# Hybrid decoder layer on eight cores: index scores scaled by a power of two, bisection steps as constants

### What does this kernel compute?

```
dots  = einsum("bthd,bsd->bths", q_idx, k_idx) * 64**-0.5
score = einsum("bth,bths->bts", w_idx, relu(dots))      # 4 index heads
score = where(key_pos <= q_pos, score, -inf)
_, idx = top_k(score, 256)                               # for each query
```

### What was edited?

Behind the maximum of a block's scores, each row gets a factor scl that is an exact power of two: the exponent bits of the maximum (bitwise and with 0x7F800000), taken from 0x7E800000. The row's scores are multiplied by it (all columns but the last 128 by a tensor_scalar, the last 128 together with the causal mask by a scalar_tensor_tensor). The row's largest absolute score then lies in one fixed binade, and the width of each halving is a constant of the program: uw = (count >= 255.5) x 2w by a tensor_scalar, thr = (thr - w) + uw by a scalar_tensor_tensor. wtab, thp and M2's instruction in T are gone; two one-column integer instructions a block come into I. The numbers of halvings, of counts and of columns counted are as before.

```diff
--- before.py
+++ after.py
@@ -239,8 +239,8 @@
     ss2, sd2, r2 = sm(2), sm(2), sm(2)
     ss3, sd3, r3 = sm(2), sm(2), sm(2)
     maxS, M2 = sm(2), sm(2)
-    wtab = sm(64).rearrange("p (a b) -> p a b", a=2)
-    thr, thp, cnt, uw, tha, thf = sm(2), sm(2), sm(2), sm(2), sm(2), sm(2)
+    scl = sm(2)
+    thr, cnt, uw, tha, thf = sm(2), sm(2), sm(2), sm(2), sm(2)
     misc = sm(8)
 
     ring = [take(BF16, [128, 2048]) for _ in range(N_RING)]
@@ -365,9 +365,9 @@
         sem("a_kiT"))
     p_xbc, a_xbc, o_halo = sem("p_xbc"), sem("a_xbc"), sem("o_halo")
     p_v, a_v, p_z, a_z = sem("p_v"), sem("a_v"), sem("p_z"), sem("a_z")
-    p_idx, a_relu, v_S, v_max, v_T, v_w, v_cnt, v_uw, v_th, v_thp, v_tf, v_negm = (
-        sem("p_idx"), sem("a_relu"), sem("v_S"), sem("v_max"), sem("v_T"), sem("v_w"), sem("v_cnt"), sem("v_uw"),
-        sem("v_th"), sem("v_thp"), sem("v_tf"), sem("v_negm"))
+    p_idx, a_relu, v_S, v_max, v_T, v_cnt, v_uw, v_th, v_tf, v_negm = (
+        sem("p_idx"), sem("a_relu"), sem("v_S"), sem("v_max"), sem("v_T"), sem("v_cnt"), sem("v_uw"),
+        sem("v_th"), sem("v_tf"), sem("v_negm"))
     p_qk, a_E, p_pv, a_lnS, a_rec, a_osb, o_mixA = (
         sem("p_qk"), sem("a_E"), sem("p_pv"), sem("a_lnS"), sem("a_rec"), sem("a_osb"), sem("o_mixA"))
     o_dtin, a_dt, o_a, p_cs, a_cst, a_ex, o_dte, o_negcs, a_dte, o_ddt = (
@@ -1179,48 +1179,51 @@
                                        in1=pert[:, c:c + wd] if h == 0 else Sc, op0=ALU.mult,
                                        op1=ALU.add).then_inc(v_S, 1)
             if kk == len(units(i)) - 1:
-                Sd = S2[:, a, nn - 128:nn]
+                Sd, tri = S2[:, a, nn - 128:nn], consts[:, CO_NEGTRI:CO_NEGTRI + 128]
                 dve.wait_ge(v_S, 2 * IU[u + 1])
-                if chosen(p):
-                    e.tensor_reduce(out=maxS[:, a:a + 1], in_=S2[:, a, 0:nn], axis=AX.X, op=ALU.max,
+                if not chosen(p):
+                    e.tensor_tensor(out=Sd, in0=Sd, in1=tri, op=ALU.add).then_inc(v_T, 1)
+                else:
+                    q = 2 * (p - p // NPS - 1) + a
+                    m, m2, sc = maxS[:, a:a + 1], M2[:, a:a + 1], scl[:, a:a + 1]
+                    e.tensor_reduce(out=m, in_=S2[:, a, 0:nn], axis=AX.X, op=ALU.max,
                                     apply_absolute_value=True).then_inc(v_max, 1)
-                    dve.wait_ge(v_max, 3 * (p - p // NPS - 1) + a + 1)
-                e.tensor_tensor(out=Sd, in0=Sd, in1=consts[:, CO_NEGTRI:CO_NEGTRI + 128], op=ALU.add).then_inc(v_T, 1)
+                    dve.wait_ge(v_max, 3 * q + 1)
+                    e.tensor_scalar(out=m2.bitcast(I32), in0=m.bitcast(I32), scalar1=0x7F800000, scalar2=None,
+                                    op0=ALU.bitwise_and).then_inc(v_max, 1)
+                    dve.wait_ge(v_max, 3 * q + 2)
+                    e.tensor_scalar(out=sc.bitcast(I32), in0=m2.bitcast(I32), scalar1=-1, scalar2=0x7E800000,
+                                    op0=ALU.mult, op1=ALU.add).then_inc(v_max, 1)
+                    dve.wait_ge(v_max, 3 * q + 3)
+                    e.tensor_scalar(out=S2[:, a, 0:nn - 128], in0=S2[:, a, 0:nn - 128], scalar1=sc, scalar2=None,
+                                    op0=ALU.mult)
+                    e.scalar_tensor_tensor(out=Sd, in0=Sd, scalar=sc, in1=tri, op0=ALU.mult,
+                                           op1=ALU.add).then_inc(v_T, 1)
 
         def stage_T(p):
             i0 = 2 * p % nt
             if chosen(p):
                 q = p - p // NPS - 1
-                dve.wait_ge(v_max, 3 * q + 2)
-                e.tensor_scalar(out=M2.bitcast(I32), in0=maxS.bitcast(I32), scalar1=0x7F800000, scalar2=None,
-                                op0=ALU.bitwise_and).then_inc(v_max, 1)
                 e.memset(thr, 0.0).then_inc(v_th, 1)
-                dve.wait_ge(v_max, 3 * q + 3)
-                for a in range(2):
-                    e.tensor_scalar(out=wtab[:, a, :], in0=consts[:, CO_POW:CO_POW + 32], scalar1=M2[:, a:a + 1],
-                                    scalar2=2.0, op0=ALU.mult, op1=ALU.mult).then_inc(v_w, 1)
-                dve.wait_ge(v_w, 2 * (q + 1))
-                dve.wait_ge(v_th, q * (N_BIS + 1) + 1)
-                e.tensor_tensor(out=thp, in0=thr, in1=wtab[:, :, 1], op=ALU.subtract).then_inc(v_thp, 1)
                 dve.wait_ge(v_T, 2 * (p + 1))
                 for k in range(N_BIS):
-                    t = q * N_BIS + k
+                    t, w = q * N_BIS + k, 2.0 ** -(k + 1)
                     dve.wait_ge(v_th, t + q + 1)
                     for a in range(2):
                         n = (i0 + a + 1) * 128
                         e.tensor_scalar(out=junk8[:, a, 0:n], in0=S2[:, a, 0:n], scalar1=thr[:, a:a + 1], scalar2=None,
                                         op0=ALU.is_ge, op1=ALU.add, accum_out=cnt[:, a:a + 1]).then_inc(v_cnt, 1)
                     dve.wait_ge(v_cnt, 2 * (t + 1))
-                    e.scalar_tensor_tensor(out=uw, in0=cnt, scalar=float(topk) - 0.5, in1=wtab[:, :, k], op0=ALU.is_ge,
-                                           op1=ALU.mult).then_inc(v_uw, 1)
+                    e.tensor_scalar(out=uw, in0=cnt, scalar1=float(topk) - 0.5, scalar2=2 * w, op0=ALU.is_ge,
+                                    op1=ALU.mult).then_inc(v_uw, 1)
                     dve.wait_ge(v_uw, t + 1)
-                    dve.wait_ge(v_thp, t + q + 1)
-                    e.tensor_tensor(out=thr, in0=uw, in1=thp, op=ALU.add).then_inc(v_th, 1)
-                    dve.wait_ge(v_th, t + q + 2)
-                    e.tensor_tensor(out=thp, in0=thr, in1=wtab[:, :, k + 2], op=ALU.subtract).then_inc(v_thp, 1)
+                    e.scalar_tensor_tensor(out=thr, in0=thr, scalar=-w, in1=uw, op0=ALU.add,
+                                           op1=ALU.add).then_inc(v_th, 1)
+                dve.wait_ge(v_th, (q + 1) * (N_BIS + 1))
                 e.scalar_tensor_tensor(out=tha, in0=thr, scalar=-1.0, in1=thr, op0=ALU.mult,
                                        op1=ALU.max).then_inc(v_tf, 1)
-                e.tensor_tensor(out=thf, in0=thr, in1=wtab[:, :, N_BIS], op=ALU.subtract).then_inc(v_tf, 1)
+                e.tensor_scalar(out=thf, in0=thr, scalar1=2.0 ** -N_BIS, scalar2=None,
+                                op0=ALU.subtract).then_inc(v_tf, 1)
                 dve.wait_ge(v_tf, 3 * q + 2)
                 e.scalar_tensor_tensor(out=thf, in0=tha, scalar=-2.4e-7, in1=thf, op0=ALU.mult,
                                        op1=ALU.add).then_inc(v_tf, 1)
```

### Where does the old version spend its time?

One profiled execution on the slowest core, in us unless ns is written; L12 is line 12 of the kernel. 1 busy time (PEld: TensorE's weight loads), 2 busy tenths in 40 slices (PEclk: granted clock), 3 DMA queues, 4 the chain that ended last, 5 costly groups with the idle time before them and its releaser, 6 DMA issues.

```text
span 3318.2 us, 46340 instructions; the slowest of 8 cores (3303.7 to 3318.2 us)
## 1 busy us (share of the span) xinstructions
PE 2226.3 (67%) x14573; PEld 1360.0 (41%) x14573; DVE 1768.8 (53%) x3138; ACT 1566.9 (47%) x2687; POOL 1122.4 (34%) x931
## 2 busy tenths in 40 slices
PE   1003559596868768586677869596868768586677
PEld 0002445454535353442435545454535353442434
DVE  1000165466685969689400435456695969789300
ACT  2213454546454554554445353546454554554542
POOL 0221342525343351423322352524343250523323
PEclk9999779797979889798787979797979889798788
DMA  6998236464545443352254646464545443342245
GB/s 195 315 322 274 74 102 203 134 199 132 186 132 172 146 147 104 131 163 97 84 172 139 211 142 207 134 197 134 184 134 171 143 146 107 121 160 101 90 165 178
DMA packets 141041, 526.47 MB, mean 159 GB/s; under 512 B 15361, under 2 KB 18433, under 8 KB 138754
## 3 DMA queue, kind: packets, MB, share of 16 engines
q1 hardware_dynamic: 134210, 498.86, 46.6%
q0 software_dynamic: 6592, 24.64, 1.8%
HBM read 480.45 MB, written 42.99 MB: 158 GB/s over the span
## 4 chain that ended last, share of the span: by engine, by line
PE 55%; ACT 16%; POOL 9%; DMA 7%; issue 7%; DVE 3%; ACTq 0%; SPq 0%; POOLq 0%; DVEq 0%
PE be L774 13%; PE be L761 11%; PE be L505 7%; DMA arena<-w_down 4%; PE al L606 4%; PE be L739 4%; PE al L622 3%; DVE arena L1178 3%; PE al L603 3%; ACT arena L947 2%; PE be L568 1%; PE al L659 1%; PE al L686 1%; POOL arena L1350 1%; POOL arena L1359 1%
## 5 line engine op out<-in xcount | busy, mean ns | idle before, releaser
L1211 DVE TENSOR_SCALAR_CACHE_REDUCE arena<-arena 128x384 int8<-128x384 f32 (+6 forms) x728 | 1045.5, 1473 | 0.8 <-issue 0.8
L1178 DVE SCALAR_TENSOR_TENSOR arena<-arena 128x512 f32<-128x512 f32 (+3 forms) x320 | 264.4, 830 | 918.4 <-ACT arena L934 898.4
L947 ACT ACTIVATE arena<-al 128x1024 bf16<-128x1024 f32 x272 | 278.5, 1024 | 466.8 <-PE al L606 295.6
L761 PE MATMUL be<-arena 128*128 128x256 bf16 x4096 | 484.5, 275 | 7.5 <-ACT arena L919 6.2
L774 PE MATMUL be<-arena 128*128 128x512 bf16 x2048 | 484.6, 384 | 0.0
L1387 POOL TENSOR_TENSOR arena<-arena 128x512 bf16<-128x512 f32 x256 | 296.4, 1158 | 411.4 <-ACT arena L1082 411.4
L761 PEld LDWEIGHTS be<-arena 128*128 128x128 bf16 x4096 | 392.0, 99 | 91.9 <-issue 37.1
L1370 POOL TENSOR_TENSOR arena<-arena 128x512 bf16<-128x512 f32 x32 | 40.5, 1267 | 838.4 <-ACT arena L956 838.4
L774 PEld LDWEIGHTS be<-arena 128*128 128x128 bf16 x2048 | 202.4, 99 | 247.5 <-issue 10.8
L505 PE MATMUL be<-arena 128*128 128x256 bf16 x2048 | 289.3, 307 | 2.8 <-ACT arena L857 2.8
L515 PE MATMUL be<-arena 128*128 128x128 bf16 x256 | 32.4, 305 | 377.7 <-ACT arena L852 377.7
(11 more groups left out here) (177 smaller groups left out, 3395.2 us busy)
## 6 DMA issues: line engine op xcount, KB each, us to landing
arena<-wblk SPq DMA_DIRECT2D x752, 512.0 KB, 4.3
arena<-x SPq DMA_DIRECT2D x64, 512.0 KB, 4.8
arena<-w_up SPq DMA_DIRECT2D x8, 2048.0 KB, 35.9
arena<-w_down SPq DMA_DIRECT2D x8, 2048.0 KB, 36.5
out<-arena SPq DMA_DIRECT2D x32, 512.0 KB, 2.9
arena<-w_in SPq DMA_DIRECT2D x8, 1408.0 KB, 20.2
wblk<-arena POOLq DMA_DIRECT2D x20, 512.0 KB, 11.9
wblk<-arena POOLq DMA_DIRECT2D x8, 1024.0 KB, 18.2
```

The lines of the kernel that those rows point to most:

```text
L761: mm = e.matmul(out=bb(k % 4)[:, f * 256:(f + 1) * 256], lhsT=wv[:, kc, f * 128:(f + 1) * 128], rhs=hnT[:, kc, :], start=(kc == 0), stop=( ...
L947: e.activation(out=flat(E_sb[n % 2]), in_=ab(0, 2), func=AF.Exp, scale=0.125).then_inc(a_E, 1)
L1178: e.scalar_tensor_tensor(out=Sc, in0=rr[n % 2][:, half, 0:wd], scalar=wI[p % 2][:, a, h:h + 1], in1=pert[:, c:c + wd] if h == 0 else Sc, o ...
L1211: e.tensor_scalar(out=junk8[:, a, 0:n], in0=S2[:, a, 0:n], scalar1=thr[:, a:a + 1], scalar2=None, op0=ALU.is_ge, op1=ALU.add, accum_out=cn ...
```

### How long did it take before?

| | us |
|---|---|
| median of 3 runs | 3320.8 (3319.19 to 3500.96) |
| the profiled execution | 3319.75 |
| its span, slowest core | 3318.2 (cores 3303.7 to 3318.2) |
| TensorE busy | 2226.3 |
| VectorE busy | 1768.8 |
| ScalarE busy | 1566.9 |
| GpSimd busy | 1122.4 |

### Did it help?

New time over old: 1.0033, so close to no change.

The changed kernel takes 3331.3 us in the median against 3320.6 us for the kernel before; the ratio of the two is 1.0033, with a 95% interval of 1.0020 to 1.0046. (About a third of all runs here, of whatever kernel, are some per cent longer because the cores of one die, sometimes of both, have a lower clock; all ratios, medians and ranges leave them out.) So it is 10.7 us slower. I had forecast 3328.5 - 3319.75 = 8.8 us slower. The profiled execution took 3332.6 us, with a span of 3330.9 us on core 5.

A forecast was written before the change was run, and what follows sets the result against it. TensorE held most of the chain, with VectorE bounding between score updates at p = 6, 7, 14, 15 and the bisection covered. Tails 7.6 us plus GpSimd waits 1.2 us, on 3319.75 us, gave 3328 us; range 3315 to 3345 us.

The forecast's parts named there:

- What bounds: TensorE holds 55% of the chain; the VectorE bisection bounds nothing in any of the 14 bisected pairs.
- The saving per halving: In the bisection, 0.08 us undisturbed plus up to 0.16 us of waiting; 2.1 to 6.3 us per pair, all in cover.
- The tail at p = 6 and 7: Block 0's added work before block 1's score updates costs the span 1.6 and 1.75 us, plus 0.3 us each for GpSimd.
- rival B: Block 0's tail is hidden: TensorE's waits are replaced elsewhere or GpSimd squares slide into it; 3316 to 3322 us; chance 0.18.
- rival A: Block 0's tail: new instructions wait behind GpSimd squares, multiplication at the reduction's rate; 3345 to 3352 us; chance 0.17.
- p = 1: Block 0's tail, with no MLP work to interleave, costs the span 0.9 us.
- p = 5 and 13: VectorE gaps among block 1's score updates, 2.25 us at p = 5, take up the 1.6 us tail; no cost.
- The end of T(7): End of pair 7's bisection: 1.1 us ahead of the SSD transposes, stays ahead; costs nothing on the span.
- (3): Sign at p = 6: block 0's reduction to block 1's first score update 1.6 us longer, with a multiplication of about 1.0 us.
- (4): Sign: TensorE's wait ahead of attention grows 1.6 to 2.1 us at p = 6 and 7, unchanged at p = 5.
- GpSimd's share of the chain: Sign: 9% of the chain of work that ended last; the prediction is wrong if it changes.
- The sum: Whole kernel: 7.6 us of block 0 tails plus 1.2 us of waiting for GpSimd, 8.8 us slower.

The follow-up runs named there:

- e11: Kernel before with only the short halvings, and every bisected pair's mask held until GpSimd is through with the SSD stage: 3319.3 and 3320.1 us in two runs.
- e5: Changed kernel without the multiplication in both blocks, integer instructions and scaled mask kept: 1.0017 times the kernel before, median 3323.7 us.
- e2: Changed kernel's maximum, integer instructions, multiplication and mask, with the table of widths and three-instruction halvings of the kernel before: 1.0019 times the kernel before.
- e1: Kernel before with only the short halvings, constant widths and no row scaling: 1.0013 times the kernel before, median 3325.6 us.
- e6: Changed kernel with block 0's multiplication done twice, the extra result unread: 1.0037 times the kernel before, median 3332.5 us.
- e3: Changed kernel with integer instructions, multiplications and masks of both blocks behind block 1's last score update: 0.9964 times the kernel before, 3309.5 us.
- e4: Changed kernel with all of block 0's tail, maximum included, behind block 1's last score update: 0.9939 times the kernel before, median 3301.4 us.

### Why was the prediction right, and where it missed?

1. **What bounds.** Right. The bisection became 4 to 15 us a pair shorter (medians of eight cores, from the memset of T to the end of the mask: 128.4 to 117.9 us at p = 5, 115.0 to 102.2 us at p = 4, 158.0 to 151.8 us at p = 7), and e11 shows this by itself to be worth nothing.
2. **The saving per halving** was undersized: 0.08 us undisturbed against 0.11 us measured, and up to 0.16 us of waiting against some 0.23 us. The three small instructions lost 540 ns together to GpSimd (1020 less three times 0.16 us), the two lose about 310 ns (637 less 0.17 and 0.16 us). I had 2.1 to 6.3 us a pair, and the mean of the 14 pairs is 8.5 us, the shorter head of T included; the new uw, a tensor_scalar, is caught as its predecessor was (352 ns in the mean). As it lay in cover, it changed nothing in the sum.
3. **The tail at p = 6 and 7.** Place right. At p = 6 the tail was lengthened by 1.8 us where I had 1.6 + 0.3, and block 1's updates ran 1.0 us quicker, because a square had been done in the tail; 0.85 us reached TensorE, at p = 6 and 14 each. This is a part of rival B, which I had at 0.18. At p = 7 the multiplication was the mis-sized term: 2.00 us, rival A's rate, where I had 1.15 us. The tail grew by 2.5 us, the updates ran 0.6 us quicker, and TensorE waited 1.8 us more, against 2.05 us in my sum. Of that only 1.4 us (p = 7) and 0.5 us (p = 15) are left in the stretches, because TensorE was busy for 0.8 and 1.1 us less in AT(6) and AT(14). That part is no merit of the forecast.
4. **p = 1.** TensorE's wait grew by 0.85 us where I had 0.9. But the stretch behind it, up to I(2), is 0.9 us shorter, so on the span p = 1 costs nothing; I had not looked at what follows.
5. **p = 5 and 13: the step failed.** I had said that gaps of 2.25 us and more would take up 1.6 us. The tail grew by 2.0 us and the wait of TensorE there is 1.44 us. The gaps were real, 2.98 us in all, but VectorE got only 0.6 us back from them: the 12 updates were busy for 11.9 us, with waits between them, and now run back to back in 14.28 us, beside seven of GpSimd's squares. With no GpSimd operation beside it an update takes 0.75 us, in both kernels; here it takes 1.19 us in the mean, where it took 0.99 us. Cost 2.8 us, predicted none; e5, without the multiplication, has 0.0 there.
6. **The end of T(7): the step failed.** I had written that it costs nothing to be earlier. The mask itself was moved forward, onto GpSimd operations that are on the chain, two at p = 7 and, on core 5, one at p = 15. TensorE's wait at p = 7 is 1.7 us longer for it, and the changed kernel's S(7) and S(15) are 2.5 us longer than those of e2; alone, in e1, the short halvings make them 3.6 us longer than before. The Trainium skill, SBUF — State Buffer, on the shared port pair, states that the one which starts first keeps the pair for its whole instruction, in either direction. The rows agree: GpSimd has 1.96 and 2.06 us in place of 1.04 and 1.26, and the mask 3.96 in place of 2.42. I had counted such waits for VectorE's small instructions and not for the mask.
7. **My own test.** I had written that I am wrong if (3) holds and (4) doesn't. (3) held: the tail is longer, by 1.8 us. (4) didn't: TensorE's wait at the entry grew by 0.85 us at p = 6 and 0.25 us at p = 7, not by 1.6 to 2.1 us, and by 1.44 us at p = 5, where it was to stay. At p = 7 the wait had only moved, into I(7); at p = 5 and 6 the account of who absorbs the tail was wrong. GpSimd's share of the chain stayed at 9%.
8. **The sum** 8.8 us against 10.7 us: 7 us in I and AT, for which I had 8.8, of which 0.6 us at p = 1 comes back; 1.8 us in S(5) and S(13), which come with the tail and for which I have no cause beyond TensorE's longer busy time; 0.9 us in S(7) and S(15), where the collisions cost 2.5 us and something else, which e2 has too, gives 1.6 us back; and smaller ones. The total was near by luck: an overestimate at p = 6 and 7 stands against omissions elsewhere.

### What carries over to other kernels?

Ask of a piece of work not only how long it is but between which two pieces it stands: 2 us ahead of the last score updates cost, and the same 2 us behind them were free, and moving them and the maximum there makes the kernel 20 us faster than the one before, about half of it, by estimate, because TensorE's matmuls themselves took less time. When an engine off the path is made faster, look at what it reaches sooner, and beside whose work: here, with the short halvings alone, a hold of 10 us ahead of a mask took 1.9 us off TensorE's wait. A gap in front of an instruction that waits for another engine need not be a reserve: of 2.98 us of gaps at p = 5 only 0.6 us could be used, as what filled them ran beside a third engine.

### What did the runs show of the hardware?

VectorE's two-input and constant-operand small instructions (0.16 us) wait out a GpSimd operation of up to 2.3 us and cost GpSimd nothing that shows: the next addition of the earlier trace rows starts 0.20 us behind the one before. Between a VectorE tensor_scalar of 1.2 us and GpSimd operations both pay: 0.7 to 1.0 us more for each of two GpSimd operations, and 1.5 us more for the two mask instructions. The f32 to f32 multiplication runs at the rate of the f32 to bf16 mask when alone (1219 ns for 1920 columns in both kernels' rows) and took 2002 ns in the mean for 1792 columns where GpSimd was squaring. TensorE's granted clock in one and the same attention stretch was 0.94 in one kernel and 0.98 in another, 3 to 4 us of 80, and 0.937 or 0.957, 1.6 us, on different cores in one execution of the same kernel. That is as much as the effects under study here, and it went with a part of a repaid cost (e6) and a larger gain (e3, e4). It stays open what decides it.
